# Two-layer attention and PEER trunk: each layer's attention pairs taken last to first for token tiles 2 and 3

### What is the reference?

```python
def reference(x, ...):                      # x: (1, 512, 1024) float32
    h = x
    for i in range(2):
        if i % 2 == 0:   # 16 heads of 64, causal, weights from suffix sums of log_sigmoid(-z)
            h = h + stick_breaking_attention(rmsnorm(h, sb_norm), sb_w_qkv, sb_w_o)
        else:            # 16 query heads, 4 key/value heads, window 128, sinks, ALiBi, QK-norm
            h = h + sliding_window_attention(rmsnorm(h, sw_norm), sw_w_qkv, sw_q_gain,
                                             sw_k_gain, sw_sinks, sw_w_o)
        h = h + peer(rmsnorm(h, ffn_norm[i]), peer_w_query[i], peer_sub_keys[i], peer_u[i], peer_v[i])
    return h

def peer(x, w_query, sub_keys, expert_u, expert_v):
    # 8 heads; each token picks 16 of 16384 experts per head by two top-16 lists
    h = jnp.einsum('cd,chkd->chk', xc, expert_u[ec])
    coef = gc * jax.nn.gelu(h)
    return jnp.einsum('chk,chkd->cd', coef, expert_v[ec])
```

### Which lines change?

In stages 1 and 3 (tiles 2 and 3) the pairs go from 7 to 0. Pair 7 of layer 0, and the second group (pairs 4 to 7) of layer 1, were the last to be used in the stage before, so their weights are not loaded again, nor is pair 7's (or the last) slice of `wo`. Pair 7's `w_q`, `w_k`, `w_v` are no longer stored by stage 0. The waits count the loads that remain. On the compute engines only indices and wait values differ.

```diff
+def pair_of(p, i):
+    return i if p % 2 == 0 else PAIRS - 1 - i
...
             def load_pair_again(i):
                 for sec, w in enumerate((w_q, w_k, w_v)):
                     sp.wait_ge(proj_done, i * PROJ + (PROJ * PAIRS + sec + 1))
-                    sp.wait_ge(qkv_stored[sec], 16 * PAIRS)
-                    sp.dma_start(w[:], qkv_laid[i, sec].rearrange("p (k c) -> p k c", c=P)).then_inc(wqkv_landed[sec], 16)
+                    sp.wait_ge(qkv_stored[sec], 16 * (PAIRS - 1))
+                    sp.dma_start(w[:], qkv_laid[pair_of(1, i), sec].rearrange("p (k c) -> p k c", c=P)).then_inc(wqkv_landed[sec], 16)
...
             for i in range(PAIRS):
-                lay_pair0(i)
                 if i + 1 < PAIRS:
+                    lay_pair0(i)
                     load_pair0(i + 1)
                 load_wo0(0, i)
                 store_kv(i, i % 2)
...
             load_peer(0)
-            sp.wait_ge(proj_done, PROJ * PAIRS + PROJ)
-            load_pair_again(0)
             load_kept(1, 0)
-            load_wo0(1, 0)
             for hd in range(PEER_HEADS):
                 lay_peer(1, hd)
             load_peer(1)
...
-                elif i is not None and p + 1 < STAGES:
-                    if p == 1:
-                        sp.wait_ge(proj_done, PROJ * PAIRS * 2 + PROJ)
+                elif p == 1 and i is not None:
+                    sp.wait_ge(proj_done, PROJ * PAIRS * 2 + PROJ)
                     load_pair1(p + 1, 0)
...
-                elif i is not None and p + 1 < STAGES:
+                elif p == 1 and i is not None:
                     load_wo1(p + 1, 0)
...
             def project_q0(p, i):
-                pe.wait_ge(wqkv_landed[0], i * 16 + 16 * (PAIRS * p + 1))
+                pe.wait_ge(wqkv_landed[0], 16 * (PAIRS * p + i + 1 - p))
...
             def project_k1(p, i):
-                pe.wait_ge(wkv_landed, 32 * (KV_PAIRS * (p % 2) + i // GROUP + 1))
+                pe.wait_ge(wkv_landed, 32 * (KV_PAIRS * (p % 2) + i // GROUP + 1 - p % 2))
```

More of the change, by code:

```diff
@@ L405, in load_pair_again @@
                     sp.wait_ge(proj_done, i * PROJ + (PROJ * PAIRS + sec + 1))
-                    sp.wait_ge(qkv_stored[sec], 16 * PAIRS)
-                    sp.dma_start(w[:], qkv_laid[i, sec].rearrange("p (k c) -> p k c", c=P)).then_inc(wqkv_landed[sec], 16)
+                    sp.wait_ge(qkv_stored[sec], 16 * (PAIRS - 1))
+                    sp.dma_start(w[:], qkv_laid[pair_of(1, i), sec].rearrange("p (k c) -> p k c", c=P)).then_inc(wqkv_landed[sec], 16)
             def load_kept(p, i):
                 sp.wait_ge(o_done, i * STEPS + STEPS * PAIRS)
-                sp.dma_start(kT[:, 0:NS], kv_kept[i, :, 0, :]).then_inc(kept_landed, 16)
-                sp.dma_start(v_tok[:, 0:NT, :].rearrange("p t c -> p (t c)"), kv_kept[i, :, 1, :]).then_inc(kept_landed, 16)
+                d = pair_of(p, i)
+                sp.dma_start(kT[:, 0:NS], kv_kept[d, :, 0, :]).then_inc(kept_landed, 16)
+                sp.dma_start(v_tok[:, 0:NT, :].rearrange("p t c -> p (t c)"), kv_kept[d, :, 1, :]).then_inc(kept_landed, 16)
             def load_wo0(p, i):
                 sp.wait_ge(wo_done, i * NT + (NT * PAIRS * p + CREDIT))
-                sp.dma_start(wo[:], wo0[:, i, :]).then_inc(wo_landed[0], 16)
+                sp.dma_start(wo[:], wo0[:, pair_of(p, i), :]).then_inc(wo_landed[0], 16)
             def load_pair1(p, i):
                 if i % GROUP == 0:
-                    j = i // GROUP
-                    sp.wait_ge(kv_done, 2 * (KV_PAIRS * (p % 2) + j) + CREDIT)
+                    j = pair_of(p, i) // GROUP
+                    sp.wait_ge(kv_done, 2 * (KV_PAIRS * (p % 2) + i // GROUP) + CREDIT)
                     sp.dma_start(w_k[:], w2[:, :, D + j * P:D + (j + 1) * P]).then_inc(wkv_landed, 16)
@@ L430, in load_wo1 @@
             def load_wo1(p, i):
-                j = i // GROUP
+                d = pair_of(p, i)
+                j = d // GROUP
                 sp.wait_ge(wo_done, i * NT + (NT * PAIRS * p + CREDIT))
@@ L434, in load_wo1 @@
                     sp.dma_start(wo[a * DH:(a + 1) * DH, :],
-                                 wo1[a][:, j, i - GROUP * j, :]).then_inc(wo_landed[1], 16)
+                                 wo1[a][:, j, d - GROUP * j, :]).then_inc(wo_landed[1], 16)
             def store_kv(i, b):
@@ L647, in copy_proj1 @@
             def copy_proj1(p, i):
-                j = i // GROUP
+                g, j = i // GROUP, pair_of(p, i) // GROUP
                 if i % GROUP == 0:
@@ L653, in copy_proj1 @@
                         act.activation(v_win[:, j, 0, :], v_win[:, j, NT, :], ACT.Copy).then_inc(kept_copied, 1)
-                        act.wait_ge(kept_copied, 2 * (j + 1))
-                    act.wait_ge(kv_done, 2 * (KV_PAIRS * (p % 2) + j + 1) + CREDIT)
+                        act.wait_ge(kept_copied, 2 * (g + 1))
+                    act.wait_ge(kv_done, 2 * (KV_PAIRS * (p % 2) + g + 1) + CREDIT)
                     act.activation(v_win[:, j, 1:NT + 1, :].rearrange("p t c -> p (t c)"), vo_bank[:, 0:NS],
@@ L889, in output @@
             def output(p, i, n, banks):
-                layer = p // 2
+                layer, later = p // 2, p % 2
                 if n == 0:
-                    pe.wait_ge(wo_landed[layer], i * (16 + 16 * layer) + (16 + 16 * layer) * (PAIRS * (p % 2) + 1))
+                    pe.wait_ge(wo_landed[layer], (16 + 16 * layer) * (PAIRS * later + i + 1 - later))
                 if layer == 0:
@@ L903, in project_q0 @@
             def project_q0(p, i):
-                pe.wait_ge(wqkv_landed[0], i * 16 + 16 * (PAIRS * p + 1))
+                pe.wait_ge(wqkv_landed[0], 16 * (PAIRS * p + i + 1 - p))
                 project_T(qk_bank[:, 0:NS], w_q, xT[p % 2]).then_inc(proj_done, 1)
             def project_k0(p, i):
-                pe.wait_ge(wqkv_landed[1], i * 16 + 16 * (PAIRS * p + 1))
+                pe.wait_ge(wqkv_landed[1], 16 * (PAIRS * p + i + 1 - p))
                 project_T(qk_bank[:, NS:2 * NS], w_k, xT[p % 2]).then_inc(proj_done, 1)
@@ L912, in project_v0 @@
                 if tiles[0] == 0:
-                    pe.wait_ge(wqkv_landed[2], i * 16 + 16 * (PAIRS * p + 1))
+                    pe.wait_ge(wqkv_landed[2], 16 * (PAIRS * p + i + 1 - p))
                 ins = project(vo_bank, w_v, xT[p % 2], tiles)
@@ L970, in project_q1 @@
             def project_q1(p, i):
-                j = i // GROUP
-                pe.wait_ge(wq_landed, 16 * (KV_PAIRS * (p % 2) + j + 1))
+                d = pair_of(p, i)
+                j = d // GROUP
+                pe.wait_ge(wq_landed, 16 * (KV_PAIRS * (p % 2) + i // GROUP + 1 - p % 2))
                 heads = w_queries[:].rearrange("p k (a g c) -> p k a g c", a=2, g=GROUP)
@@ L977, in project_q1 @@
                         ins = pe.matmul(qk_bank[:, n * P:(n + 1) * P].rearrange("p (a c) -> p a c", a=2),
-                                        xT[p % 2][:, k, n * P:(n + 1) * P], heads[:, k, :, i - GROUP * j, :],
+                                        xT[p % 2][:, k, n * P:(n + 1) * P], heads[:, k, :, d - GROUP * j, :],
                                         start=(k == 0), stop=(k == KC - 1))
@@ L1367, in biased1 @@
             def biased1(p, i, a):
-                j = i // GROUP
-                hd = i + (GROUP * j + GROUP * a)
+                d = pair_of(p, i)
+                hd = d + GROUP * (d // GROUP) + GROUP * a
                 slope, sink = neg_slope[:, hd:hd + 1], sink_b[:, hd:hd + 1]
```

### What did one profiled run look like?

The page is one execution under the profiler, slowest core; times in us unless marked ns, Lnnn a source line. Parts: engine busy times, 40 slices in busy tenths (PEclk is TensorE's granted clock), DMA queues, the critical chain, the costliest instruction groups (busy, mean ns, idle before and its releaser), DMA issues.

```text
span 3115.1 us, 31035 instructions
## 1 busy us (share of the span) xinstructions
PE 2459.0 (79%) x9168; PEld 1050.8 (34%) x9168; DVE 2326.9 (75%) x5659; ACT 632.5 (20%) x2156; POOL 1964.8 (63%) x2114
## 2 busy tenths in 40 slices
PE   8937888897777788788777878888777777778777
PEld 6634354453122233233322323433322222222211
DVE  2348877788777778888877878878877777777774
ACT  2312221323011122212311222222211011110111
POOL 1126766567777766576676666665677766677775
PEclk9968999999999999899999989999899999999999
DMA  9889999999999999999999999999999999999999
GB/s 290 276 295 391 406 409 392 390 392 396 410 409 410 409 403 345 393 404 393 384 409 410 402 360 365 401 402 352 357 409 409 410 410 410 410 409 408 407 397 346
DMA packets 378421, 1205.44 MB, mean 387 GB/s; under 512 B 37008, under 2 KB 96912, under 8 KB 374928
## 3 DMA queue, kind: packets, MB, share of 16 engines
q0 software_dynamic: 294912, 1073.87, 87.6%
q1 hardware_dynamic: 83344, 129.59, 12.2%
HBM read 1186.54 MB, written 35.65 MB: 392 GB/s over the span
## 4 chain that ended last, share of the span: by engine, by line
DMA 27%; PE 26%; DVE 25%; POOL 11%; issue 9%; SPq 1%; ACT 1%; DVEq 0%; ACTq 0%; POOLq 0%
DMA u_ring<-in_peer_u,expert 18%; PE acc L1087 11%; DVE u_ring L1471 9%; DMA v_ring<-in_peer_v,row_expert 7%; POOL v_ring L552 6%; POOL u_ring L552 5%; PE qk_bank L877 4%; PE vo_bank L884 1%; DVE h L1324 1%; DVE h L1479 1%; PE vo_bank L1018 1%; PE z_bank L930 1%; SPq L376 1%; PE vo_bank L957 1%; DVE x_cur L1467 1%
## 5 line engine op out<-in xcount | busy, mean ns | idle before, releaser
L1087 PE MATMUL acc<-v_ring,weight 128*32 128x512 f32 x4096 | 1539.2, 638 | 363.1 <-DMA v_ring<-in_peer_v,row_expert 307.0
L1471 DVE CUSTOM_DVE_ANT_0 u_ring<-u_ring,x_cur 128x1024 f32<-128x1024 f32 x1024 | 1226.1, 1218 | 398.6 <-DMA u_ring<-in_peer_u,expert 383.8
L552 POOL DMA_INDIRECT v_ring<-in_peer_v,row_expert x1024 | 972.9, 950 | 618.4 <-PE acc L1087 347.5
L552 POOL DMA_INDIRECT u_ring<-in_peer_u,expert x1024 | 974.6, 952 | 381.5 <-issue 265.4
L1087 PEld LDWEIGHTS acc<-v_ring,weight 128*32 128x32 f32 x4096 | 332.9, 114 | 1354.5 <-DMA v_ring<-in_peer_v,row_expert 697.9
L877 PE MATMUL qk_bank<-xT,peer_w 128*128 128x256 f32 x992 | 229.0, 385 | 0.0
L739 ACT ACTIVATE weight<-row_mask,row_coef 128x32 f32<-128x32 f32 x1024 | 224.1, 307 | 2.2
L877 PEld LDWEIGHTS qk_bank<-xT,peer_w 128*128 128x128 f32 x992 | 185.4, 192 | 48.4 <-issue 25.1
L722 ACT ACTIVATE gelu_exp<-g 128x16 f32<-128x16 f32 x64 | 13.6, 213 | 922.1 <-DVE g L1488 922.1
L1479 DVE TENSOR_TENSOR h<-acc,h 128x512 f32<-128x512 f32 x128 | 82.0, 682 | 38.4 <-PE acc L1087 38.4
L548 POOL TENSOR_SCALAR_AFFINE_SELECT work<-work 128x128 f32<-128x128 f32 x32 | 13.6, 438 | 137.1 <-ACT work L634 136.8
(11 more groups left out here) (214 smaller groups left out, 2463.6 us busy)
## 6 DMA issues: line engine op xcount, KB each, us to landing
peer_w<-peer_laid SPq DMA_DIRECT2D x26, 1152.0 KB, 8.4
peer_laid<-in_peer_w_query SPq DMA_DIRECT2D x16, 1024.0 KB, 7.8
u_ring<-in_peer_u,expert POOLq DMA_INDIRECT x1024, 13.6
v_ring<-in_peer_v,row_expert POOLq DMA_INDIRECT x1024, 13.6
wo<-in_sb_w_o SPq DMA_DIRECT2D x16, 512.0 KB, 5.6
w_queries<-in_sw_w_qkv SPq DMA_DIRECT2D x4, 2048.0 KB, 32.4
wo<-in_sw_w_o SPq DMA_DIRECT2D x32, 256.0 KB
w_queries<-in_sb_w_qkv SPq DMA_DIRECT2D x8, 512.0 KB, 5.0
```

The costliest lines, as they stand in the source:

```text
L552: pool.indirect_dma_start(ring[:, slot, :], None, table.rearrange("l e d -> (l e) d"), bass.IndirectOffsetOnAxis(ap=rows, axis=0), element ...
L1087: ins = pe.matmul(acc[c][g * GROUP_ROWS:(g + 1) * GROUP_ROWS, :], weight[:, octet_of(k), :], v_ring[:, k % SLOTS, c * BANK:(c + 1) * BANK] ...
L1471: dve.tensor_tensor_reduce(row, row, x_cur[:], 1.0, 0.0, ALU.mult, ALU.add, hid[:, n % 2, k:k + 1]).then_inc(u_slots_free, 1)
```

### How long did it take before?

| | before |
|---|---|
| median of 3 runs | 3119.79 us (3114.43 to 3121.3) |
| the profiled execution's own time | 3116.83 us |
| its span | 3115.1 us |
| PE (matmul) busy | 79% |
| DVE busy | 75% |
| POOL busy | 63% |
| ACT busy | 20% |
| DMA moved | 1205.44 MB, mean 387 GB/s |
| of that, by GpSimd's gathers | 1073.87 MB |
| of that, by SyncE's queue | 129.59 MB |
| chain that ended last | DMA 27%, PE 26%, DVE 25%, POOL 11%, issue 9% |

### What happened to the run time?

New time over old: 0.9974, so close to no change.

| | before | changed |
|---|---|---|
| median (range), 7 runs each | 3120.4 us (3114.43 to 3122.82) | 3111.42 us (3107.43 to 3115.55) |
| ratio, 95% interval | 1 | 0.9974 (0.9963 to 0.9985) |
| span of the profiled execution | 3115.1 us | 3109.2 us |

The change saves 9.0 us by the medians and 8.1 us by the ratio (0.0026 x 3120.4), with an interval of 4.7 to 11.5 us. The prediction was 14 us.

A forecast was written before the change was run, and what follows sets the result against it. The prediction took the DMA engines as the limit at both hand-overs. Its terms, -5.8 - 9.2 + 1 = -14 us against 3120.4 us before, gave 3106 us, with a range of 3097 to 3117.

The forecast's parts named there:

- The early hand-over: Stage 0 to stage 1, about 130 to 225 us: 2.1 MB fewer ahead of the second PEER head's weights, landing 5.8 us earlier.
- All that follows moves with them: After the second PEER head's weights land 5.8 us earlier in slot 0, everything later was to shift equally.
- Pair 7's store is worth nothing: Stage 0's dropped 1.6 MB store left before a stretch with the engines at 0.61, so nothing was counted for it.
- The late hand-over: Stage 2 to stage 3, about 1450 to 1520 us: saturated engines, 3.7 MB fewer at 401 GB/s saves 9.2 us, less 1.
- The 1 us that the forecast took off for this: Stage 2 to stage 3: part may be lost in attention slots where TensorE is busy 19 of 20 us; 1 us.
- Nothing is added: Whole kernel: compute engines do the same operations in another order, later loads of each stage keep their places; no cost.

### Why was the prediction right, and in which step it was wrong?

The time, 3111.42 us, lay inside 3097 to 3117 and the direction was right. Of the 14 us forecast, 8 to 9 came.

**The main cause.** The kernel got faster because the 16 DMA engines, which limit it at the two hand-overs, have 5.8 MB less to load there (the 1.6 MB of pair 7's store were free); the order in which the pairs are taken has no part in it that the runs can show. With the reversed order and every transfer kept, the kernel took 3122.17 us against 3122.14 before, a ratio of 0.9999 (0.9989 to 1.0009). The larger part comes from the hand-over from stage 2 to stage 3: with that half of the change alone, 3114.37 us, by its ratio 7.5 us less.

**The early hand-over: the weights of the second PEER head land 5.8 us earlier.** Nearly the right size where it acts. TensorE's wait for them was 40.7, 41.1 and 40.8 us in the three kernels that kept the loads and 34.4 to 36.4 us in the five that did not, on average 35.8: 5.1 us shorter. Slot 0, the first PEER unit, went from 54.7 to 49.4 us on average. The forecast divided all bytes by the full rate; the engines had been at 0.61 from 140 to 160 us, so part of the pair weights may have gone through in time that nobody else wanted, a possible reason for the missing 0.7 us. On the trace's own clock the changed kernel uses these weights only 2.7 us earlier than the kernel before (219.67 and 222.35 us), since it comes to slot 0 1.6 us later. That delay begins in the first sixteen projection matmuls, which took 3.7 us in the three traces in which at most one of the two stages is reversed, 5.4 to 5.9 us in the five with both reversed, at a granted clock shown as 1.00 in all. The forecast has no term for it, and its cause stays open. Between traces that reach slot 0 within 0.7 us of each other the weights come 4.4 us earlier (the early half alone against the kernel before) and 4.7 to 6.3 us earlier (the four kernels with both halves against the reversed order with all loads kept). "All that follows moves with them" isn't settled by the times: this half alone was worth 2.8 us with an interval from 0 to 5.6. By the traces slot 11 ends 5.7 us sooner after the start of slot 0 (581.8 us on average with it, 587.5 without), but single traces scatter there by as much.

**Pair 7's store is worth nothing.** Right: with the store put back the kernel took 3109.23 us, and TensorE's wait was 36.4 us as without it.

**The late hand-over: a unit's time follows its bytes, 3.7 MB / 401 GB/s = 9.2 us, less 1.** This is the step that failed, though its sum came near, 7.5 us measured for 8.2; that was luck, as two errors cancelled. By it, fetching `w_queries` again (2.1 MB) had to give back 5.2 us; it gave back none (3110.32 us), and fetching `w_k` and `w_v` again instead gave back none that the runs can show (3111.55 us). The two errors:

- The price by bytes was too low. From 1495 to 1590 us SyncE's queue took 18.5% of the 16 engines' time before and 5.1% in the changed kernel: the removed transfers took 12.7 us and not 9.2. `w_k` and `w_v`, 1.05 MB in 2080 packets of about 504 bytes, took 5.3 us, 5.1 us per MB; `w_queries`, in 1040 packets of about 2 KB, 2.8 us per MB; the gathers 2.6 (89.1% of 95 us for 32.68 MB). The Trainium skill's page "Perfetto Trace Analysis" says under "DMA Optimizations" that transfers under 2 KB carry a large overhead each; this trace agrees, with twice the price per byte at 504 bytes.
- The time does not follow the DMA engines all the way down. Once they have less to do, the slots (one PEER unit each) come to a pace of their own: in the changed kernel the engines idle for 6.2 us between 1500 and 1600 us. 12.7 removed less 6.2 left idle is 6.5 us, beside 7.5 measured in the time and 7.3 in slots 21 to 34; with all of these loads put back, and only the early half kept, the kernel took 3118.33 us, 6.9 more than the changed one by the medians and 5.3 by the ratios. The 1 us that the forecast took off for this was a sixth of what it was.

What the pace of their own is can in part be read from the waits of slot 29. Before, 1540 to 1587 us:

```profile
PEld acc L1087 <- DMA v_ring<-in_peer_v,row_expert: 18.6, 11, 3.7
...
DVE u_ring L1471 <- DMA u_ring<-in_peer_u,expert: 8.2, 7, 1.4
```

In the changed kernel, 1540 to 1582 us:

```profile
...
PE z_bank L874 <- DVE xn L1309: 9.3, 1, 9.3
POOL v_ring L556 <- PE acc L1092: 8.8, 4, 6.1
ACT xT L611 <- PE z_bank L874: 7.6, 2, 7.2
PEld acc L1092 <- DMA v_ring<-in_peer_v,row_expert: 6.5, 3, 3.0
```

Before, TensorE's weight loads and VectorE's products wait for gathered rows, for 18.6 and 8.2 us. Now the wait for `u` rows is no longer among the largest, that for `v` rows is 6.5 us, and TensorE's longest is for VectorE's normalised tokens: slot 29 also turns the next tiles for PEER. The chain that ended last from 1536 to 1590 us says the same. Before:

```profile
by line: DMA u_ring<-in_peer_u,expert 44.0%; DMA v_ring<-in_peer_v,row_expert 26.9%; DVE u_ring L1471 6.4%; issue 4.3%; DVE xn L1304 4.0%; PE acc L1087 3.5%; POOL u_ring L552 1.7%; DVE onehot L1451 1.3%; DVE onehot L1453 1.3%; DVE picked L1
```

After:

```profile
by line: DVE u_ring L1476 32.0%; PE acc L1092 13.0%; issue 9.3%; DVE h L1329 4.6%; DVE h L1484 4.4%; PE vo_bank L1023 3.0%; DVE xn L1309 2.8%; DVE x_cur L1472 2.3%; PE z_bank L902 2.0%; DVE rest L1410 2.0%; DVE half_idx L1412 2.0%; DVE half
```

71% of that stretch ran through transfers before, and after the change the largest share is VectorE's products. Not all of this shift is the work of the removed loads. With the reversed order and every load kept, slot 29 took 42.8 us, against 48.0 before and 41.3 in the changed kernel, and waited 11.4 us for `v` and 1.7 us for `u` rows, while the slots ahead of it were longer and slots 21 to 34 took 647.9 us, as before. So the loads' effect is read from that sum and from the medians, and the floor from this slot only as far as this: with `w_queries` back and the DMA engines at 1.03 it took 40.7 us, no longer than with them at 0.93. No run here made VectorE's part shorter, so that it sets the floor is read from the chain and not tested.

**"Nothing is added".** Right within 0.1%: the reversed order with all transfers kept came to 0.9999 (0.9989 to 1.0009). The 1.6 us lost at the start of the changed kernel's trace are too small to be seen in that.

**What stays open.** The halves alone sum to 10.3 us, the whole change gave 8.1 by its ratio and the forecast was 14; the intervals, about 3 us each way, don't allow the missing time to be placed. In the traces slots 35 to 43 take 427.2 to 429.9 us in the six kernels that reverse stage 3 and 426.9 and 427.7 in the two that don't; a cost of some 1.6 us there is possible and not shown. Of the late loads, the slice of `wo` was never put back alone, nor were `w_queries`, `w_k` and `w_v` put back together, so that only the sum of their engine time counts is argued from the single loads and from all of them.

### What carries over to other kernels?

Where DMA engines limit a stretch, removed traffic pays only down to the pace of the compute chain in the same slots: price it by the time that the transfer takes of the engines (queue share times stretch), not by its bytes, and look how far below the DMA time the next limit lies. Putting removed transfers back one at a time shows this: each of the two that were tried was free alone, though all of them together cost nearly the whole gain of that hand-over, so such a test by itself would have called both worthless. A transfer that stands ahead of an urgent one in the same queue is worth its own time in that wait, if the engines are full from its issue on.

### What did the runs show of the hardware?

- The latency of a gather doesn't tell the time. Over 1495 to 1590 us a gather of `u` rows took 14.9 us from issue to landing before and 10.7 us with the order reversed and all loads kept, and these two kernels took the same time (3122.14 and 3122.17 us). It took 6.9 us in the changed kernel and 11.2 us with `w_queries` back, and these took the same time too (3111.42 and 3110.32 us). The rows, in that order:

```profile
u_ring<-in_peer_u,expert POOLq DMA_INDIRECT x31, 14.9
```

```profile
u_ring<-in_peer_u,expert POOLq DMA_INDIRECT x31, 10.7
```

```profile
u_ring<-in_peer_u,expert POOLq DMA_INDIRECT x32, 6.9
```

```profile
u_ring<-in_peer_u,expert POOLq DMA_INDIRECT x33, 11.2
```

- Runs of one unchanged kernel spread over more than the effect looked for (3115.98 to 3126.34 us in 28 runs of the kernel before), and single traces of kernels with the same transfers differ by 5 us over slots 0 to 11 but by 0.8 us over slots 44 to 62: the spread lies where attention is woven into the units.
